# Banded attention scores that contract over a head's own 64 rows

**Profile.** How to read it: one execution, slowest core, us unless ns; L and a number is a source line. 1 busy time by engine, 2 the same in 40 slices (tenths; PEclk the granted TensorE clock), 3 DMA queues, 4 the chain that set the end, 5 groups by cost and what they waited for, 6 DMA issues and landing times.

```text
span 2024.5 us, 36669 instructions; the slowest of 8 cores (2011.7 to 2024.5 us)
## 1 busy us (share of the span) xinstructions
PE 1911.7 (94%) x14267; PEld 1043.6 (52%) x14532; DVE 1257.4 (62%) x2725; ACT 1228.9 (61%) x2333; POOL 168.8 (8%) x416
## 2 busy tenths in 40 slices
PE   5889999998999999999989999999999999999996
PEld 2355565654556564444434455555445555555453
DVE  4666655456665544675767757564766755376868
ACT  2466585855658576766634475666546657676664
POOL 5000000000000000001120000000000000000000
PEclk9999999999999999999989999999999999999998
DMA  9422212121211193747742211111211208355523
GB/s 182 125 87 89 64 53 68 46 66 58 90 50 49 38 253 109 230 161 175 183 127 66 76 35 58 49 48 36 74 61 38 61 24 202 129 153 169 163 78 120
DMA packets 84790, 199.43 MB, mean 99 GB/s; under 512 B 9750, under 2 KB 26890, under 8 KB 82058
## 3 DMA queue, kind: packets, MB, share of 16 engines
q1 hardware_dynamic: 75050, 167.19, 25.5%
q0 software_dynamic: 9568, 29.89, 8.7%
HBM read 172.27 MB, written 52.03 MB: 111 GB/s over the span
## 4 chain that ended last, share of the span: by engine, by line
PE 81%; DVE 8%; ACT 5%; DMA 3%; issue 2%; POOL 1%; POOLq 0%; DVEq 0%; SPq 0%
PE psa L104 79%; ACT sb_pt L111 3%; DMA sb_w<-w_in 2%; PE psa L107 1%; DVE sb_pt L115 1%; DVE sb_sc L115 1%; ACT sb_sc L111 1%; DVE sb_mx L123 1%; DVE sb_hb L123 1%; POOL sb_rwc L115 1%; DVE sb_qa L126 1%; DVE sb_sg L123 1%; DMA sb_rb<-rows 1%; DVE sb_pt L123 0%; DVE sb_ona L115 0%
## 5 line engine op out<-in xcount | busy, mean ns | idle before, releaser
L111 ACT ACTIVATE sb_pt<-psa 128x512 bf16<-128x512 f32 (+3 forms) x1248 | 608.4, 556 | 84.9 <-PE psa L104 74.9
L104 PE MATMUL psa<-sb_hb,sb_w 128*128 128x512 bf16 x2495 | 602.8, 383 | 16.9 <-DVE sb_sg L123 5.3
L104 PEld LDWEIGHTS psa<-sb_hb,sb_w 128*128 128x128 bf16 x2560 | 243.6, 99 | 293.4 <-issue 14.8
L104 PE MATMUL psa<-sb_qb,sb_ckt 128*128 128x512 bf16 (+3 forms) x1226 | 323.2, 346 | 7.3 <-DVE sb_mx L123 2.7
L115 DVE TENSOR_TENSOR sb_pt<-sb_pt,sb_eb 128x256 bf16<-128x256 bf16 (+2 forms) x608 | 176.3, 295 | 136.7 <-ACT sb_pt L111 126.0
L104 PE MATMUL psa<-sb_w,sb_hb 128*128 128x512 bf16 x1011 | 241.8, 385 | 6.6 <-DMA sb_w<-w_in 3.9
L104 PE MATMUL psa<-sb_ckvt,sb_pt 128*128 128x129 bf16 x2176 | 224.2, 220 | 8.9 <-POOL sb_pt L132 5.0
L104 PEld LDWEIGHTS psa<-sb_ckvt,sb_pt 128*128 128x128 bf16 x2176 | 168.6, 98 | 99.8 <-POOL sb_pt L132 8.1
L104 PE MATMUL psa<-sb_qa,sb_ka 128*128 128x256 bf16 (+3 forms) x846 | 194.4, 295 | 6.1 <-DVE sb_mx L123 2.6
L104 PEld LDWEIGHTS psa<-sb_va,sb_pt 128*128 128x128 bf16 x2240 | 134.3, 98 | 93.1 <-DVE sb_pt L115 24.5
L111 ACT ACTIVATE sb_sc<-psa 128x512 f32<-128x512 f32 x161 | 96.2, 598 | 133.4 <-PE psa L104 128.4
(11 more groups left out here) (162 smaller groups left out, 2499.3 us busy)
## 6 DMA issues: line engine op xcount, KB each, us to landing
sb_xs<-x SPq DMA_DIRECT2D x72, 256.0 KB, 3.3
mixd<-sb_mx SPq DMA_DIRECT2D x128, 128.0 KB, 1.9
sb_xs<-h SPq DMA_DIRECT2D x56, 256.0 KB, 4.4
sb_w<-w_in POOLq DMA_DIRECT2D x24, 512.0 KB, 12.7
sb_rb<-rows SPq DMA_DIRECT2D x38, 256.0 KB, 3.5
sb_w<-mixd SPq DMA_DIRECT2D x8, 1024.0 KB, 8.5
sb_w<-x SPq DMA_DIRECT2D x16, 512.0 KB, 12.0
h<-sb_w SPq DMA_DIRECT2D x16, 512.0 KB, 6.1
```

The costliest lines, as they stand in the source:

```text
L104: return self.place(lambda h: h.matmul(out, lhsT=lhsT, rhs=rhs, start=start, stop=stop, skip_group_check=skip))
L111: return self.place(lambda h: h.activation(out=out, in_=in_, func=func, scale=scale))
```

**Starting point.**

- median of 3 runs: 2024.14 us
- the profiled execution: 2026.05 us, span 2024.5 us
- TensorE (PE) busy: 1911.7 us, 94%
- PE weight loads (PEld) busy, over PE: 1043.6 us, 52%
- VectorE (DVE) busy: 1257.4 us, 62%
- ScalarE (ACT) busy: 1228.9 us, 61%
- GpSimd (POOL) busy: 168.8 us, 8%
- chain that ended last: PE 81%, DVE 8%, ACT 5%, DMA 3%, issue 2%, POOL 1%
- granted TensorE clock, mean by core: 0.987 to 0.993 of full speed
- VectorE multiplications by the bias table, one per unit of A: 608

**Reference program.**

```python
for i in range(DEPTH):
    z = rmsnorm(h, norm_mix[i]) @ w_in[i]
    q_a, k_a, v_a, gate_a, c_q, c_kv, k_rope_raw, gate_b = split_cols(z, IN_SIZES)
    o_a = chunked_relpos_attention(q_a, k_a, v_a, rel_bias[i])   # 8 heads of 64, band of 9 chunks of 64
    o_b = mla_attention(c_q, c_kv, k_rope_raw, ...)              # 4 heads, block-causal
    h = h + concat([o_a * silu(gate_a), o_b * silu(gate_b)]) @ w_out[i]
    h = h + (p[i] @ w_pe[i]) * sigmoid(rmsnorm(h, norm_ple[i]) @ w_pg[i] + b_pg[i])
return rmsnorm(h, norm_final)
# in chunked_relpos_attention:
    s = einsum('bnqhd,bnkhd->bhnqk', qc, kb) * 64 ** -0.5        # contraction over 64
    pr = softmax(where(valid, s + bias, -inf))
    o = einsum('bhnqk,bnkhd->bnqhd', pr, vb)
```

**Modification.** A banded score takes the 64 rows of its head from both operands. The query tile is held once; tiles 0 and 2 are copied whole by ScalarE, tiles 1 and 3 whole by VectorE, and a bank is free after one copy. The fills of zeros go, the waits on them become waits on the fill of `VA`, and the cost model that orders the program is told of the new copies.

```diff
 # Pace.spend
-    self.take_round(max(self.on_act(self.pe, 0.6), self.on_dve(self.pe, 0.7)))
+    self.take_round(self.on_dve(self.pe, 0.7) if tile % 2 else self.on_act(self.pe, 0.6))
 # TensorE, banded_scores
-    pe.wait_ge(*C.at("aproj", l, n, "qa", T_QA + 3))
+    pe.wait_ge(*C.at("aproj", l, n, "qa", T_QA + 2))
     pe.wait_ge(*C.at("dproj", l, n, T_QA + 3))
...
-    m = pe.matmul(PS[bank][:, q0 * 128:q1 * 128], KA[:, a:a + 128], qav[:, c, half, q0 * 128:q1 * 128], True, True)
+    r = slice(half * 64, half * 64 + 64)
+    m = pe.matmul(PS[bank][:, q0 * 128:q1 * 128], KA[r, a:a + 128], QA[r, c * 512 + q0 * 128:c * 512 + q1 * 128], True, True)
 # TensorE, what frees a bank of the projection
-    free[bank] = [("aproj", l, n, "qa", tile), ("dproj", l, n, tile)]
+    free[bank] = [("dproj", l, n, tile) if tile % 2 else ("aproj", l, n, "qa", tile)]
 # ScalarE
-    ac.wait_ge(*C.at("pz", l, n, tile))
-    ac.act(qav[0:64, tile - T_QA, 0, :], PS[bank][0:64, :], AF.Copy)
+    if tile % 2 == 0:
+        if n == 0:
+            ac.wait_ge(*C.at("gmem", "va", l))
+        ac.wait_ge(*C.at("pz", l, n, tile))
+        ac.act(QA[:, (tile - T_QA) * 512:(tile - T_QA + 1) * 512], PS[bank], AF.Copy)
 # VectorE, copy of keys
-    dv.wait_ge(*C.at("gmem", "qa", l))
+    dv.wait_ge(*C.at("gmem", "va", l))
 # VectorE, copy of queries
-    if n == 0:
-        dv.wait_ge(*C.at("gmem", "qa", l))
-    dv.wait_ge(*C.at("pz", l, n, tile))
-    dv.copy(qav[64:128, tile, 1, :], PS[bank][64:128, :])
+    if tile % 2 == 1:
+        dv.wait_ge(*C.at("pz", l, n, tile))
+        dv.copy(QA[:, tile * 512:(tile + 1) * 512], PS[bank])
 # GpSimd, at the start of each layer
-    po.fill(qav[64:128, :, 0, :], 0.0)
-    po.fill(qav[0:64, :, 1, :], 0.0)
```

More of the change, by code:

```diff
@@ L699, in build_program @@
         W1f = W1[:, :, :].rearrange("p a b -> p (a b)")
-        qav = QA[:, :].rearrange("p (c k t) -> p c k t", c=4, k=2)
         CQN = [ptv(6), ptv(7)]
@@ L842, in banded_scores @@
                     a = ring * 2048 + c * 512 + j % 4 * 128
-                    m = pe.matmul(PS[bank][:, q0 * 128:q1 * 128], KA[:, a:a + 128], qav[:, c, half, q0 * 128:q1 * 128], True, True)
+                    r = slice(half * 64, half * 64 + 64)
+                    m = pe.matmul(PS[bank][:, q0 * 128:q1 * 128], KA[r, a:a + 128], QA[r, c * 512 + q0 * 128:c * 512 + q1 * 128], True,
+                                  True)
                     if i == len(tl) - 1:
@@ L1179, in scalar_program @@
                     elif T_QA <= tile < T_KA:
-                        ac.wait_ge(*C.at("pz", l, n, tile))
-                        ac.act(qav[0:64, tile - T_QA, 0, :], PS[bank][0:64, :], AF.Copy).then_inc(
-                            *C.up("aproj", l, n, "qa", tile))
+                        if tile % 2 == 0:
+                            if n == 0:
+                                ac.wait_ge(*C.at("gmem", "va", l))
+                            ac.wait_ge(*C.at("pz", l, n, tile))
+                            ac.act(QA[:, (tile - T_QA) * 512:(tile - T_QA + 1) * 512], PS[bank], AF.Copy).then_inc(
+                                *C.up("aproj", l, n, "qa", tile))
                     elif T_CQ <= tile < T_CKV:
@@ L1407, in vector_program @@
                     elif tile < T_KA:
-                        if n == 0:
-                            dv.wait_ge(*C.at("gmem", "qa", l))
-                        dv.wait_ge(*C.at("pz", l, n, tile))
-                        dv.copy(qav[64:128, tile, 1, :], PS[bank][64:128, :]).then_inc(*C.up("dproj", l, n, tile))
+                        if tile % 2 == 1:
+                            dv.wait_ge(*C.at("pz", l, n, tile))
+                            dv.copy(QA[:, tile * 512:(tile + 1) * 512], PS[bank]).then_inc(*C.up("dproj", l, n, tile))
                     else:
@@ L1639, in pool_program @@
                         before[0] = C.at("gmem", "va", 0)
[L1640 to L1645, removed]
                     for i in range(2):
@@ L1723, in pool_program @@
                         po.wait_ge(*C.at(f"st0_{k}", 0, NG - 2, 2 * k + 1))
[L1724 to L1729, removed]
                     for k in range(4):
```

**Estimate beforehand.** The prediction took TensorE to bound the kernel where the change acts. It added 55 us for changes of form and took off 4 us for lighter copies: 2024 + 55 - 4 = 2075 us, range 2008 to 2150.

**Effect.** The edit cost 4.0% of the run time.

The changed kernel takes 2105.59 us (median of 4 runs, 2104.19 to 2108.71) against 2024.78 us of the kernel before (4 runs): a ratio of 1.0396, 95% interval 1.0383 to 1.0409, some 81 us.

The account below looks back on a forecast made before the run.

Parts of the forecast that it names:

- What bounds the kernel: Whole kernel, notably attention: TensorE is the bound, busy 94% of the span, 81% of the chain, groups following without idle time.
- A matmul's time goes by its columns, not its rows: Banded scores: each of the 896 keeps its time, though half the contraction rows were zeros.
- A pause at each change of form: TensorE around the 608 banded groups: some 1,216 changes between 128 and 64 rows add 55 us, at most 199 us.
- about a quarter, 45 ns each: Each change of form: estimated share of the 164 ns passage left exposed, as weight loads and streams may partly overlap; 55 us.
- The copies: Query copies: 32 fewer on ScalarE and 32 on VectorE, little of it on the path; with slightly different order, 4 us gained.
- The other side: TensorE takes 64-row matmuls among 128-row ones without a stop; only lighter copies show, about 2017 us; chance of faster 0.33.

**Why the prediction was right, and which term was too small.**

**The main cause.** The kernel became slower (ratio 1.0396, 81 us) because TensorE pauses for about 0.1 us whenever it goes from matmuls on 128 rows to matmuls on 64 rows or back, and the banded scores stand between other work, so that the program has 1,184 such changes. Between two kernels that differ only in the rows of the scores, and run the same matmuls in the same order, the times from one matmul's start to the next grew by 95.8 us in all at those changes (median 96 ns on the way in, 93 ns on the way out) and not elsewhere (minus 3.5 us). With the scores on 64 rows and the copies as before the kernel took 1.0446 times the time before; with the new copies and scores on 128 rows it took 0.9949 times (this one leaves out the separation of the two heads, and has as many instructions and columns). Only half of the heads on 64 rows, which makes 576 changes, gave 1.0210.

**What bounds the kernel: right.** The prediction took TensorE as the bound in attention, with its groups following each other without idle time. In a timeline of the kernel before, the group after a 512-column score started 0.21 us later; in the changed kernel 0.32 us later. Nearly all of the pause reached the end: from the kernel with the new copies alone to the changed one, PE's busy time rose by 105 us, its idle time fell by 13 us, and the span grew by 92 us.

**A matmul's time goes by its columns, not its rows: right.** A score of 384 columns took 329 ns on 64 rows and 327 ns on 128, and where its weight load started with it, the next matmul of its group started 173 ns later in both forms; halving the rows gave nothing back. When a third of the 64-row matmuls went back to 128 rows with the number of changes kept, the time stayed the same (1.0446 both times), so the loss does not go by 64-row matmuls either.

**A pause at each change of form: right in kind, too small.** The step that failed is "about a quarter, 45 ns each", a guess from the 164 ns that a one-column matmul takes from start to end in the profile, which models the end: 55 us for 1,216 changes. In the timelines the pause is about 100 ns; in PE's busy time it is 105.1 us / 1,184 = 89 ns; in the kernel's time, with what falls into waits that TensorE had anyhow, it is 0.0446 x 2024.78 us = 90 us, or 76 ns for each change, and 74 ns when only 576 are made. The sum with measured terms is 2024.8 + 90 - 10 = 2105 us. The guess that loads and streams "may still overlap in part" is what the trace denies: the next group's weight load, which in the kernel before ran under the score, started some 0.1 us after the score's last column had streamed. The measured time lies in the stated range, 2008 to 2150 us, but that range held a gain as well as a loss; what came out as forecast is the mechanism and the direction, which had been given a chance of 0.58.

The Trainium skill, "TensorEngine Tiling (Array Packing)", section "Key Properties", says that changing the tiling mode drains the TensorE. It gives no time; the trace agrees in that a pause stands at the changes, and shows its price, about 0.1 us, but not whether the array runs empty in it. The same page's section "Theoretical Speedup" has up to twice the speed for a contraction of at most 64. No run here shows any of it: the pair of heads does not run side by side, since groups of 128 rows stand between almost all of them.

**The copies: right in kind, if anything too small.** Half as many copies, each as long as before (ScalarE 597 ns, VectorE 692 ns), were put at 4 us gained, as most of them lay off the critical path. Alone they gave 0.51%, about 10 us (interval 3 to 17 us, which holds the 4 us). VectorE's share of the chain fell from 8% to 6% in that kernel, and its copies of queries, 1% of the chain before, are not in the list. Whether the lighter engines or the banks that come free after one copy matter more was not separated.

**The other side.** The prediction's way to a faster kernel, TensorE taking both forms without a stop, came out only for the part that has no change of form: the copies alone, at 2017.29 us, are where it had put that kernel (2017 us). That the two agree so closely is luck: the prediction's own term of 4 us gives 2020 us there, and the measured gain is known only to within 7 us either way.

**What to carry to other kernels.**

Taking zero rows out of a contraction saved no TensorE time by itself here, since a matmul took the time of its columns (384 columns 329 ns on 64 rows, 327 ns on 128); if the 64-row matmuls then stand singly among 128-row ones, each change of form cost some 0.1 us, half the stream of a 512-column matmul. Count the changes in the program's order, not the matmuls, and look for weight loads that no longer run under the matmul before them ("issue" ahead of PEld). Copying a tile whole on one engine in turn, instead of in halves on two, was worth half a per cent here, but with a contraction over 128 rows it leaves two heads mixed in one score, so another way to keep them apart would be needed.

**What the runs showed of the hardware that was not expected.**

- The pause hardly depends on what precedes or follows or on the direction, as far as the timelines show: 0.10 us after 384 or 512 columns on 64 rows, 0.09 us after four value matmuls on 128 rows, and 0.10 us inside a group of two. Between two groups that both have 64 rows there is none.
- It is shorter than the 164 ns that the profile gives a one-column matmul, but the profile models that end, so this does not say how much of a passage is added. The load of the next weights starts after the pause. The load's own 93 to 98 ns are not the pause: where a load starts with its matmul and no form changes, the next matmul comes only some 0.01 us later than where the load ran ahead. Whether the array has to run empty or only the load is held back was not tried.
- The two counts of changes that were run give the same cost within the measurement: 74 ns each for 576, 76 ns each for 1,184.
